# Twelve projection blocks in pairs, with seven products of summed operands in four of eight chunk pairs

## Chip, cores and metric

The kernel runs on one core of one Trainium2 chip. The metric is the device time of one execution in microseconds (us), and what is compared is the median of several runs of each kernel. In the profile the engines are PE (TensorE, the matmuls), PEld (its weight loads), DVE (VectorE), ACT (ScalarE), POOL (GpSimd) and SP (SyncE); a name with q (SPq, POOLq) is an engine's own queue of DMA issues and waits.

## The reference

Two transformer blocks in float32 over 256 tokens and a model width of 2048 run one after the other. The part that matters here is the first matrix product of the first block:

```
h    = rmsnorm(x, g_mix)            # 256 x 2048
proj = h @ w_in                     # w_in: 2048 x 10240
q_sb, k_sb, v_sb, q_ca, k_ca, v_ca, gate_sb, gate_ca = split(proj)
```

The first 6144 columns of `proj` are the queries, keys and values of 8 + 8 attention heads, the other 4096 two gates. Two kinds of attention over the heads follow, then output projections, a feed-forward part and the second block. The results are float32 and are held to float32 accuracy.

## The kernel before

**Units.** All weights come as one stream of 919 units. A unit is two chunks of 128 weight rows by 512 columns, placed side by side as 128 x 1024 float32 (512 KB). A block is 512 output columns for all 256 tokens (two token tiles of 128), so a block of `w_in` takes 8 units; stage `win` has 20 blocks, of which the first 12 are the heads' columns and the last 8 the gates'.

**Three terms.** Float32 accuracy is reached with the engine's faster float32r format: each operand is split into a high part and what is left over. For one unit ACT writes `w_hi` from `raw` (L1287), DVE writes `w_lo = raw - w_hi` (L1883), and PE adds x_hi·w_hi and x_lo·w_hi (L853) and x_hi·w_lo (L859) into a PSUM bank. Two chunks, two token tiles and three terms make 12 matmuls of 128 x 512 per unit (function `unit`).

**Rings.** `raw`, `w_hi` and `w_lo` each have 4 slots (`RING`), and the unit number picks the slot in all three. SP's queue asks for the load of unit u+4 when DVE has finished the low part of unit u (`lo_ready`, L407 to L410). ACT may split a unit when its load has landed (`raw_landed`) and PE has used the unit four before it (`unit_used`). ACT and DVE work three units ahead of PE (`LEAD`); each of these engines takes its instructions in the order in which they are written.

**Order in the stage.** Blocks use PSUM banks `acc[0:2]` and `acc[2:4]` in turn. At a block's end ACT scales its two banks by `rstd` into `tile[b]` (`scale_out`, L1339), which raises `sums_out`; POOL stores the tile to `d_in` in DRAM (L447). PE starts a block when the block two before it has been scaled. DVE has nothing but the low parts to do in the first 12 blocks.

**Heads.** Beside the last 8 blocks of `win` the attention runs, four heads per two blocks. POOL loads a head from `d_in` with four block-wise loads of queries and keys (L525) and one of values (L528), all counted on `at_loaded[j]`. In POOL's order the first four heads' loads stand behind the store of block 10, and the store of block 11 stands behind them:

```
store_tile(din_v, At(10), 0, sums_out, written(blk("win", 10)))
pool.wait_ge(tile_moved[1], 16 * (STORED["win"] + 5 + 1))
pool.wait_ge(tile_moved[0], 16 * (STORED["win"] + 6 + 1))
for j in range(4):
    load_head(j, None, At(j // 2))
store_tile(din_v, At(11), 1, sums_out, written(blk("win", 11)))
```

DVE waits for `at_loaded[0]` ahead of its first low part of that loop and turns queries and keys (L2021); PE waits for the turned ones (`at_qk`) ahead of the third unit of block 12 and multiplies them (L930).

**Beside the first blocks** POOL also builds the relative-position bias: it writes a skewed copy of 1.5 MB to DRAM (`d_skew`, L506) and loads it back (L509, L510).

Of the kernel before, what the change touches and what calls it, by code (L numbers as in the profile page):

```python
# [6 lines left out]
F32 = mybir.dt.float32  # L7
# [6 lines left out]
P = 128  # L14
# [42 lines left out]
for _n, _nb, _ub in STAGES:  # L57
    U0[_n], B0[_n] = _u, _b
    _u += (_nb or 1) * _ub
    _b += _nb  # L60
N_UNITS = _u
SPLIT_T = 4
AHEAD = 6
# [37 lines left out]
def program(nc, io, ctx):  # L101
# [61 lines left out]
    e_rows = place("e_rows", [8, H3], F32, T0 + 30 * K)  # L163
    bias = place("bias", [P, 8, H3], F32, T0 + 32 * K)

    gates = [place(f"gates{s}", [P, 2, TH, NBW], F32, WD + 64 * K + 8 * K * s) for s in range(2)]
# [122 lines left out]
    lo_ready = sem("lo_ready")  # L289
    unit_used = sem("unit_used")  # L290
    sums_out = sem("sums_out")
    tile_ready = sem("tile_ready")
# [16 lines left out]
    rstd_ready = sem("rstd_ready")  # L309
    zeroed = sem("zeroed")  # L310
    const_ready = sem("const_ready")
# [9 lines left out]
    e_built = sem("e_built")  # L321
    bias_in, bias_ready = sem("bias_in"), sem("bias_ready")

# [74 lines left out]
    def written(b):  # L398

        return b.times(1, 3)  # L400

    block = ctx.enter_context(nc.Block())


    @block.sync
    def _(sp):
        def load(u):  # L407
            sp.wait_ge(lo_ready, u.times(1, 1))
            sp.dma_start(raw[:, u.slot, :], stream[bass.ds(u.times(1), 1), :, :].rearrange("a p n -> p (a n)"))\
              .then_inc(raw_landed[u.slot], 16)  # L410
# [11 lines left out]
        with sp.Fori(0, N_UNITS // RING - 1) as i:  # L422
            for s in range(RING):
                load(At(RING + s, i, RING))
        for u in range(N_UNITS // RING * RING, N_UNITS):
            load(At(u))
# [10 lines left out]
    def _(pool):  # L437
# [17 lines left out]
        pool.dma_start(posi[:, :], io["positions"]).then_inc(tile_moved[0], 16)  # L455
        pool.memset(ident[:, :], 0.0).then_inc(zeroed, 1)
        pool.memset(past[:, :], 0.0).then_inc(zeroed, 1)
        pool.memset(expo[:, :], -0.5).then_inc(zeroed, 1)
        pool.wait_ge(zeroed, 1)
        pool.affine_select(out=ident[:, :], in_=ident[:, :], compare_op=ALU.not_equal, fill=1.0, base=0,  # L460
# [3 lines left out]
        for b in range(2):  # L464
# [7 lines left out]
                           pattern=[[1, P]], channel_multiplier=-1).then_inc(mask_ready, 1)  # L472
        pool.wait_ge(zeroed, 3)
        for at in (0, TOK):
# [37 lines left out]

        pool.memset(bias[0:CHUNK, :, CHUNK:P], NEG).then_inc(bias_ready, 1)
        pool.memset(bias[0:CHUNK, :, H3 - CHUNK:H3], NEG).then_inc(bias_ready, 1)
        din_v = halves(d_in)
# [219 lines left out]
        pool.memset(causal[:, :], 0.0).then_inc(mask_ready, 1)  # L735
        pool.wait_ge(mask_ready, 5)
        for at in (0, TOK):
# [104 lines left out]
    def _(pe):  # L842
# [69 lines left out]
        pe.wait_ge(const_ready, 1)  # L912
# [369 lines left out]
    def _(act):  # L1282
        def split(u):
# [3 lines left out]
            nc.scalar.activation(w_hi[:, u.slot, :], raw[:, u.slot, :], ACT.Copy).then_inc(hi_ready, 1)  # L1287

        def splits(stage, units, first, i, per, hook=None):
# [76 lines left out]
        def beside_mem(b, k):  # L1366
            if b == 0 and k + LEAD < 8:
                mem_high(k + LEAD)
            if (b, k) in ((0, 6), (0, 7), (1, 2), (1, 3)):
                n = ((0, 6), (0, 7), (1, 2), (1, 3)).index((b, k))  # L1370
                act.wait_ge(xin_landed[n % 2], 16 * (n // 2 + 1))
                square(xin[n % 2], 0, At(n), n or None)
            if (b, k) == (1, 6):
                mem_out(0)
            if b == 2:
                x_high(k)
            if (b, k) in ((3, 0), (3, 1), (3, 5), (3, 6)):
# [500 lines left out]
    def _(dve):  # L1878
        def split(u):
# [994 lines left out]
```

## Time and profile before

| | |
|---|---|
| median of 3 runs | 2628.5 us (2628.02 to 2628.66) |
| the profiled execution | 2629.57 us, of which its span is 2628.0 us |
| PE busy | 2616.2 us of the span, 12005 matmuls |
| DVE busy | 1567.4 us |
| ACT busy | 1355.2 us |
| mean granted clock of TensorE | 0.999 |

The span runs from the first to the last instruction; the 1.57 us beside it lie outside every engine's work. Busy time of an engine counts its instructions, not its waits.

### The profile page before, as it was taken

The page shows a single profiled execution, that of the slowest core. Times are in us where ns is not written, and L with a number is a line of the kernel's source. Part 1 is how long each engine was busy: PE and PEld are TensorE (multiplying, and loading weights), DVE is VectorE, ACT ScalarE, POOL GpSimd, SP SyncE. Part 2 cuts the span into 40 slices and gives each one's busy share as a digit, 9 for nine tenths or more (in the row PEclk, how much of TensorE's full clock was granted, in tenths as well). Part 3 has the DMA queues.
Part 4 walks back from the last instruction along what each step waited for, and adds up shares of the span by engine and source line. Part 5 has one row for each costly group of instructions (what it writes and reads, how often), then busy time and mean ns, then how long its engine had stood idle before and what let it go on. Part 6 is the DMA issues. An engine that isn't in the chain of part 4 may idle for free.

```text
span 2628.0 us, 35552 instructions
## 1 busy us (share of the span) xinstructions
PE 2616.2 (100%) x12005; PEld 2171.8 (83%) x12005; DVE 1567.4 (60%) x1830; ACT 1355.2 (52%) x1782; POOL 346.3 (13%) x542
## 2 busy tenths in 40 slices
PE   9999999999999999999999999999999999999998
PEld 7888888888888888888888888888878889888887
DVE  6444456667555555555555575445787855557864
ACT  6544455655444444444444555446667545554443
POOL 2100033211110000000000121001111010123300
PEclk9999999999999999999999999999999999999999
DMA  8876677678866767677766787667788887787875
GB/s 306 311 234 216 219 236 215 213 244 275 254 222 210 224 210 226 211 223 227 219 217 211 256 248 252 207 206 247 241 259 256 249 251 227 224 273 223 225 231 162
DMA packets 176792, 614.92 MB, mean 234 GB/s; under 512 B 23488, under 2 KB 26608, under 8 KB 176432
## 3 DMA queue, kind: packets, MB, share of 16 engines
q1 hardware_dynamic: 133920, 485.55, 56.9%
q0 software_dynamic: 38256, 124.22, 16.2%
q10 hardware_dynamic: 4512, 3.73, 0.5%
q8 instruction: 69, 1.13, 0.2%
q14 instruction: 35, 0.29, 0.0%
HBM read 560.93 MB, written 54.05 MB: 234 GB/s over the span
## 4 chain that ended last, share of the span: by engine, by line
PE 96%; ACT 1%; DVE 1%; DMA 1%; issue 0%; POOLq 0%; POOL 0%; SPq 0%; DVEq 0%; ACTq 0%
PE acc L853 61%; PE acc L859 31%; DMA raw<-stream 1%; ACT w_hi L1287 0%; PE ps_s L1230 0%; PE ps_s L1231 0%; DVE w_lo L1883 0%; DVE cv L2369 0%; ACT dec L1635 0%; PE ps_s L931 0%; PE ps_y L944 0%; PE ps_y L1042 0%; PE ps_s L1023 0%; PE turn L1125 0%; PE turn L1237 0%
## 5 line engine op out<-in xcount | busy, mean ns | idle before, releaser
L1883 DVE TENSOR_TENSOR w_lo<-raw,w_hi 128x1024 fp32r<-128x1024 f32 x918 | 1117.0, 1222 | 872.4 <-ACT w_hi L1287 865.4
L1287 ACT ACTIVATE w_hi<-raw 128x1024 fp32r<-128x1024 f32 x919 | 964.6, 1058 | 929.3 <-PE acc L859 811.9
L853 PE MATMUL acc<-w_hi,x_t_hi 128*128 128x512 f32 (+1 forms) x2400 | 948.7, 395 | 0.0
L853 PE MATMUL acc<-w_hi,x_t_lo 128*128 128x512 f32 (+1 forms) x2400 | 932.7, 389 | 0.0
L859 PE MATMUL acc<-w_lo,x_t_hi 128*128 128x512 f32 (+1 forms) x2400 | 640.1, 388 | 0.5 <-DVE w_lo L1883 0.5
L859 PEld LDWEIGHTS acc<-w_lo,x_t_hi 128*128 128x128 f32 x2400 | 450.2, 188 | 93.5 <-DVE w_lo L1883 1.6
L853 PEld LDWEIGHTS acc<-w_hi,x_t_lo 128*128 128x128 f32 x2400 | 450.8, 188 | 91.5 <-issue 1.9
L853 PEld LDWEIGHTS acc<-w_hi,x_t_hi 128*128 128x128 f32 x2400 | 450.7, 188 | 91.4 <-issue 1.9
L853 PE MATMUL acc<-w_hi,ff_t_hi 128*128 128x512 f32 x352 | 136.9, 389 | 0.0
L853 PE MATMUL acc<-w_hi,ff_t_lo 128*128 128x512 f32 x352 | 136.9, 389 | 0.0
L859 PE MATMUL acc<-w_lo,ff_t_hi 128*128 128x512 f32 x352 | 94.1, 389 | 0.0
L853 PE MATMUL acc<-w_hi,z_t_hi 128*128 128x512 f32 x224 | 87.3, 390 | 0.0
L853 PE MATMUL acc<-w_hi,z_t_lo 128*128 128x512 f32 x224 | 87.2, 389 | 0.0
L853 PEld LDWEIGHTS acc<-w_hi,ff_t_lo 128*128 128x128 f32 x352 | 66.1, 188 | 13.8
L859 PEld LDWEIGHTS acc<-w_lo,ff_t_hi 128*128 128x128 f32 x352 | 66.1, 188 | 13.8
L853 PEld LDWEIGHTS acc<-w_hi,ff_t_hi 128*128 128x128 f32 x352 | 66.0, 188 | 13.7
L447 POOL DMA_DIRECT2D d_x<-tile x16 | 11.6, 726 | 432.5 <-DVE tile L2141 274.7
L859 PE MATMUL acc<-w_lo,z_t_hi 128*128 128x512 f32 x224 | 59.9, 389 | 0.0
L603 POOL DMA_DIRECT2D d_h<-tile x11 | 8.0, 726 | 384.6 <-DVE tile L2166 384.6
L853 PE MATMUL acc<-w_hi,o_t_hi 128*128 128x512 f32 x144 | 56.5, 393 | 0.0
L853 PE MATMUL acc<-w_hi,o_t_lo 128*128 128x512 f32 x144 | 56.1, 389 | 0.0
L853 PE MATMUL acc<-w_hi,lat_t_hi 128*128 128x512 f32 x136 | 55.0, 404 | 0.0
(385 smaller groups left out, 2649.0 us busy)
## 6 DMA issues: line engine op xcount, KB each, us to landing
raw<-stream SPq DMA_DIRECT2D x919, 512.0 KB, 4.3
d_in<-tile POOLq DMA_DIRECT2D x20, 512.0 KB, 3.7
d_ev<-tile POOLq DMA_DIRECT2D x20, 512.0 KB, 4.5
d_x<-tile POOLq DMA_DIRECT2D x16, 512.0 KB, 4.1
r_b<-d_x POOLq DMA_DIRECT2D x64, 128.0 KB, 5.5
xin<-d_x POOLq DMA_DIRECT2D x16, 512.0 KB, 7.7
d_h<-tile POOLq DMA_DIRECT2D x14, 512.0 KB, 5.6
h_b<-d_h POOLq DMA_DIRECT2D x56, 128.0 KB, 4.2
```

The lines of the kernel that those rows point to most:

```text
L447: pool.dma_start(dst[:, :, bass.ds(b.times(NBW), NBW)], tile[slot][:, :, :])\
L603: pool.dma_start(halves(d_h), tile[0][:, :, :]).then_inc(cols_in, 16)
L853: nc.tensor.matmul(out, src[x][:, chunk + c, t * P:(t + 1) * P], w_hi[:, s, w], start=first and c == 0 and x == 0, stop=False)
L859: mm = nc.tensor.matmul(acc[2 * bank + t][:, 0:width], src[0][:, chunk + c, t * P:(t + 1) * P], w_lo[:, s, w], start=False, stop=last and ...
L1287: nc.scalar.activation(w_hi[:, u.slot, :], raw[:, u.slot, :], ACT.Copy).then_inc(hi_ready, 1)
L1883: nc.vector.tensor_tensor(w_lo[:, s, :], raw[:, s, :], w_hi[:, s, :].bitcast(F32), ALU.subtract).then_inc(lo_ready, 1)
```

## The change

The first 12 blocks of `win` become a stage of their own, `pairs`: two neighbouring blocks are done together, six times. For each of the eight chunk pairs k of a pair of blocks the weights are a 2 x 2 arrangement of 128 x 512 pieces (two chunks by two blocks), and so is the source (two token tiles by two chunks): eight products. Chunk pairs 0, 3, 6 and 7 stay "plain": two units, eight products. Chunk pairs 1, 2, 4 and 5 are "steps" in the manner of Strassen and Winograd: seven products of sums of the pieces. A step has four units: the first as loaded; the second of which only one half is used; and two that are made of weight sums (`t_w`, written by `weight_sums` on DVE, then split like a load). A pair has so 24 units, of which 16 are loaded, in the order plain 0, steps 1 and 2, plain 3, steps 4 and 5, plain 6 and 7.

The sums of the source (`s_w`, `s_hi`, `s_lo`) are made once, beside the stage before. Four of the seven products go to four PSUM banks `q`, the rest to the four banks `c` of the outputs; all eight banks are in use, and the two sets change places from pair to pair. After the last step of a pair ACT copies one bank and DVE adds up the others (`drain`); after the pair's last plain units DVE adds these to `c` (`closing`) and ACT scales the two tiles, the first after unit 22 and the second after unit 23. The rings of `raw` and of `w_hi`/`w_lo` are now counted apart. What POOL does is as before, with renumbered semaphores.

```
+STEPS = (1, 2, 4, 5)
+PAIR = []
+for _k in range(8):
+    PAIR += [("step" if _k in STEPS else "plain", _k, j) for j in range(4 if _k in STEPS else 2)]
...
     @block.sync
+        with sp.Fori(0, 3) as i:
+            for r in range(len(LOADS)):
+                n = LOADS[r - RING] - (2 * PU if r < RING else 0)
+                both = PAIR[n % PU][0] == "step" and PAIR[n % PU][2] == 0
+                sp.wait_ge(lo_ready, At(U0["pairs"] + n, i, 2 * PU).times(1, RING + 1 + both))
+                fetch(At(U0["pairs"] + r, i, len(LOADS)))
...
     @block.tensor
-        with pe.Fori(0, 6) as i:
-            for b in range(2):
-                pe.wait_ge(sums_out, blk("win", b, i).times(1, 1))
-                for k in range(8):
-                    source(TURN["x"], k)
-                    unit(At(U0["win"] + 8 * b + k, i, 16), x_t, UCH * k, b, k == 0, k == 7)
+        def products(u, todo):
+            pe.wait_ge(hi_ready, u.times(1, 1))
+            for a, half, out, first, _ in todo:
+                w = w_hi[:, u.slot, half * NBW:(half + 1) * NBW]
+                for x in range(2):
+                    nc.tensor.matmul(out[:, :], a[x], w, start=first and x == 0, stop=False)
+            pe.wait_ge(lo_ready, u.times(1, 1 + RING))
+            for a, half, out, _, last in todo:
+                mm = nc.tensor.matmul(out[:, :], a[0], w_lo[:, u.slot, half * NBW:(half + 1) * NBW],
+                                      start=False, stop=last)
+            mm.then_inc(unit_used, 1)
+        def step(u, n, k, c, q):
+            def s_of(j):
+                return s_hi[:, n, j, :], s_lo[:, n, j, :]
+            f, e = n == 0, n == len(STEPS) - 1
+            products(u, [(x_of(0, 2 * k), 0, q[0], f, e), (x_of(0, 2 * k + 1), 1, c[0][0], False, False)])
+            products(u + 1, [(s_of(3), 1, c[1][0], False, False)])
+            products(u + 2, [(s_of(0), 0, q[1], f, e), (s_of(2), 1, q[3], f, e)])
+            products(u + 3, [(s_of(1), 0, q[2], f, e), (x_of(1, 2 * k + 1), 1, c[0][1], False, False)])
+        def plain(u, k, c):
+            products(u, [(x_of(t, 2 * k + h), h, c[t], k == 0 and h == 0, k == 7 and h == 1)
+                         for h in range(2) for t in range(TH)])
...
     @block.scalar
-        with act.Fori(0, 6) as i:
-            for b in range(2):
-                splits("win", 8, 8 * b, i, 16)
-                scale_out(At(U0["win"] + 8 * b + 7, i, 16), b, At(STORED["win"], i, 1).times(16, 16), 1)
+                for n in range(PU):
+                    if n == STEP_AT[-1] + 2:
+                        summed(At(U0["pairs"] + PU * r + STEP_AT[-1], i, 2 * PU))
+                        nc.scalar.activation(v_w[:, 0, :], q[:, :], ACT.Copy).then_inc(w_act, 1)
...
+                for b in range(2):
+                    act.wait_ge(w_sum, At(S_SUMS + W_ALL * r + W_ALL - 1 + b, i, 2 * W_ALL).times(1))
+                    for t in range(TH):
+                        last = nc.scalar.activation(tile[b][:, t, :], tile[b][:, t, :], ACT.Copy, scale=rstd[:, 2 + t:3 + t])
+                    last.then_inc(sums_out, 1)
...
     @block.vector
+        def weight_sums(u, r, count):
+            dve.wait_ge(raw_landed[r.slot], r.landed())
+            dve.wait_ge(raw_landed[(r + 1).slot], (r + 1).landed())
+            dve.wait_ge(lo_ready, u.times(1, RING))
...
+            nc.vector.tensor_tensor(t1, b12, b11, ALU.subtract).then_inc(w_sum, 1)
+            nc.vector.tensor_tensor(t3, b22, b12, ALU.subtract).then_inc(w_sum, 1)
+            dve.wait_ge(w_sum, count.times(1, 1))
+            nc.vector.tensor_tensor(t2, t1, b22, ALU.subtract).then_inc(w_sum, 1)
+            dve.wait_ge(w_sum, count.times(1, 3))
+            nc.vector.tensor_tensor(t4, b21, t2, ALU.add).then_inc(w_sum, 1)
...
+        def drain(u, q, count, copied):
+            summed(u)
+            dve.wait_ge(w_act, copied)
+            nc.vector.tensor_tensor(v_w[:, 2, :], q[2][:, :], v_w[:, 0, :], ALU.add).then_inc(w_sum, 1)
...
+        def closing(u, c, b, stored, count):
+            summed(u)
...
+            for t in range(TH):
+                last = nc.vector.tensor_tensor(tile[b][:, t, :], c[2 * b + t][:, :], v_w[:, 2 * b + t, :], ALU.add)
+            last.then_inc(w_sum, 1)
...
-        with dve.Fori(0, 6) as i:
-            for b in range(2):
-                splits("win", 8, 8 * b, i, 16)
+                for n in range(PU):
+                    if n + LEAD - 1 in STEP_AT:
+                        m = STEP_AT.index(n + LEAD - 1)
+                        weight_sums(at(n + LEAD - 1), raw_of(PU * r + n + LEAD - 1, i), sums(4 * m))
+                    if n == STEP_AT[-1] + 5:
+                        drain(at(STEP_AT[-1] + 3), q, sums(W_FIRST), At(S_ACTS + r, i, 2).times(1, 1))
+                    if n == PU - 1:
+                        closing(at(PU - 2), c, 0, stored, sums(W_FIRST + 3).times(1))
+                    kind, _, j = PAIR[(n + LEAD) % PU]
+                    if j < 2:
+                        split_pair(at(n + LEAD), raw_of(PU * r + n + LEAD, i), kind == "step" and j == 1)
+                    else:
+                        split_made(at(n + LEAD), j - 2)
+                closing(at(PU - 1), c, 1, stored, sums(W_FIRST + 3).times(1))
```

## Rows read from the trace of the kernel before

**Rows 1.** The page: busy us, share of span and instructions of each engine.

```profile
PE 2616.2 (100%) x12005; PEld 2171.8 (83%) x12005; DVE 1567.4 (60%) x1830; ACT 1355.2 (52%) x1782; POOL 346.3 (13%) x542
```

**Rows 2.** Two stretches: busy us of five engines, then clock, DMA share, GB/s.

```profile
94.50:138.00 43.50, 43.50 (x193) 36.04 (x192) 21.89 (x20) 20.75 (x23) 6.93 (x10) 1.00 0.91 313
138.00:181.60 43.60, 43.60 (x194) 36.08 (x193) 19.68 (x17) 19.28 (x20) 1.43 (x2) 1.00 0.69 226
```

**Rows 3.** The timeline: first matmuls of two units, ACT and DVE beside.

```profile
219.86 0.39 PE L853 MATMUL acc<-w_hi,x_t_hi 128*128 128x512 f32 x1
220.06 1.06 ACT L1287 ACTIVATE w_hi<-raw 128x1024 fp32r<-128x1024 f32 x1 [1.66 <-PE acc L859]
221.16 1.23 DVE L1883 TENSOR_TENSOR w_lo<-raw,w_hi 128x1024 fp32r<-128x1024 f32 x1 [1.50 <-ACT w_hi L1287]
222.58 0.39 PE L853 MATMUL acc<-w_hi,x_t_hi 128*128 128x512 f32 x1
225.50 1.27 ACT L1339 ACTIVATE tile<-acc,rstd 128x512 f32<-128x512 f32 x2 [1.66 <-PE acc L859]
226.66 1.06 ACT L1287 ACTIVATE w_hi<-raw 128x1024 fp32r<-128x1024 f32 x1
```

**Rows 4.** The timeline of DVE, instructions back to back.

```profile
468.65 0.55 DVE L2041 SCALAR_TENSOR_TENSOR drop<-z_sb,keep 128x384 f32<-128x384 f32 x1
469.23 0.42 DVE L2045 TENSOR_TENSOR_SCAN left<-ones,drop 128x128 f32<-128x128 f32 x1
...
667.46 1.29 DVE L2141 TENSOR_TENSOR tile<-acc,xin 128x512 f32<-128x512 f32 x2 [0.34 <-PE acc L859]
668.67 1.21 DVE L1883 TENSOR_TENSOR w_lo<-raw,w_hi 128x1024 fp32r<-128x1024 f32 x1
```

**Rows 5.** Loads of the stream, 182 to 330 us, with landing times.

```profile
raw<-stream SPq DMA_DIRECT2D x55, 512.0 KB, 4.2
...
DMA to landing us min/median/max: 3.1/4.2/4.8
```

**Rows 6.** The timeline: three low parts, the load that the last frees.

```profile
100.53 3.50 DVE L1883 TENSOR_TENSOR w_lo<-raw,w_hi 128x1024 fp32r<-128x1024 f32 x3 [2.57 <-ACT w_hi L1287]
...
104.19 0.33 SPq L409 DMA_DIRECT2D raw<-stream  x1
```

**Rows 7.** Skewed copy at 95 to 138 us; the load issued at 107.0.

```profile
d_skew<-d_e POOLq DMA_DIRECT2D x1, 1536.0 KB, 13.4
...
L409 SPq DMA_DIRECT2D raw<-stream x1: 333/333/333, 107.0 to 107.0; - x1
...
DMA to landing us min/median/max: 10.2/10.2/10.2
```

**Rows 8.** Block 10's store, head 0's loads, its last landing, their users.

```profile
335.95 0.71 POOL L447 DMA_DIRECT2D d_in<-tile  x1 [20.78 <-ACT tile L1339]
340.55 2.33 POOL L525 DMA_DIRECT2D qk_b<-d_in  x4 [3.89 <-DMA d_in<-tile]
342.88 0.72 POOL L528 DMA_DIRECT2D v_h<-d_in  x1
...
DMA to landing us min/median/max: 5.9/5.9/5.9
...
355.58 0.70 DVE L2021 STREAM_TRANSPOSE qk_t<-qk_b 128x512 f32<-128x512 f32 x1
361.30 0.38 PE L930 MATMUL ps_s<-qk_t 128*128 128x128 f32 x2
```

**Rows 9.** Stretches at the end (clock third from the end); the first matmuls.

```profile
2618.00:2620.00 2.00, 1.49 (x7) 0.91 (x5) 0.62 (x2) 0.00 (x0) 0.00 (x0) 1.00 0.93 312
2622.00:2624.00 2.00, 0.00 (x0) 0.00 (x0) 1.28 (x3) 0.72 (x1) 0.18 (x1) 0.57 0.22 80
2624.00:2626.00 2.00, 0.00 (x0) 0.00 (x0) 0.00 (x0) 0.00 (x0) 0.00 (x0) 0.50 1.05 339
...
L902 PE MATMUL ps_s<-ones 128*128 128x256 f32 x12 | 5.5, 648 | 1.5 <-DVE ones L1957 1.5
```

More of the change, by code:

```diff
@@ L61 @@
 N_UNITS = _u
+U0["win"] -= 96
+B0["win"] -= 12
+STEPS = (1, 2, 4, 5)
+PAIR = []
+for _k in range(8):
+    PAIR += [("step" if _k in STEPS else "plain", _k, j) for j in range(4 if _k in STEPS else 2)]
+PU = len(PAIR)
+MADE = sum(kind == "step" and j >= 2 for kind, _, j in PAIR)
+STEP_AT = [PAIR.index(("step", k, 0)) for k in STEPS]
+PAIRS_END = U0["pairs"] + 6 * PU
+W_FIRST = 4 * len(STEPS)
+W_ALL = W_FIRST + 5
+LOADS = [n for n, (_, _, j) in enumerate(2 * PAIR) if j < 2]
 SPLIT_T = 4
@@ L406, in _, with fetch, load @@
     def _(sp):
-        def load(u):
+        def fetch(r):
+            sp.dma_start(raw[:, r.slot, :], stream[bass.ds(r.times(1), 1), :, :].rearrange("a p n -> p (a n)"))\
+              .then_inc(raw_landed[r.slot], 16)
+        def load(u, skipped=0):
             sp.wait_ge(lo_ready, u.times(1, 1))
-            sp.dma_start(raw[:, u.slot, :], stream[bass.ds(u.times(1), 1), :, :].rearrange("a p n -> p (a n)"))\
-              .then_inc(raw_landed[u.slot], 16)
+            fetch(At(u.k - skipped, u.i, u.per))
         def load_mem_c(n):
@@ L421, in _ @@
             load_mem_c(u + 1)
-        with sp.Fori(0, N_UNITS // RING - 1) as i:
+        with sp.Fori(0, U0["pairs"] // RING - 1) as i:
             for s in range(RING):
                 load(At(RING + s, i, RING))
-        for u in range(N_UNITS // RING * RING, N_UNITS):
-            load(At(u))
+        with sp.Fori(0, 3) as i:
[4 more added lines that the diff above has]
+                fetch(At(U0["pairs"] + r, i, len(LOADS)))
+        with sp.Fori(0, (N_UNITS - PAIRS_END) // RING) as i:
+            for s in range(RING):
+                load(At(PAIRS_END + s, i, RING), 6 * MADE)
+        for u in range(N_UNITS - (N_UNITS - PAIRS_END) % RING, N_UNITS):
+            load(At(u), 6 * MADE)
         out_v = halves(io["out"])
@@ new lines, in x_of @@
+        def x_of(t, chunk):
+            return tuple(h[:, chunk, t * P:(t + 1) * P] for h in x_t)
+        def products(u, todo):
[9 more added lines that the diff above has]
+            mm.then_inc(unit_used, 1)
@@ new lines, in plain @@
+        def plain(u, k, c):
+            products(u, [(x_of(t, 2 * k + h), h, c[t], k == 0 and h == 0, k == 7 and h == 1)
+                         for h in range(2) for t in range(TH)])
+        with pe.Fori(0, 3) as i:
+            for r in range(2):
+                c, q = (own, acc) if r == 0 else (acc, own)
+                c = (c[0:2], c[2:4])
+                pe.wait_ge(w_sum, At(S_SUMS + W_ALL * r, i, 2 * W_ALL).times(1, -2))
+                for n, (kind, k, j) in enumerate(PAIR):
+                    u = At(U0["pairs"] + PU * r + n, i, 2 * PU)
+                    if j == 0:
+                        source(TURN["x"], k)
+                    if kind == "plain":
+                        plain(u, k, c[j])
+                    elif j == 0:
+                        if k == STEPS[0]:
+                            pe.wait_ge(sums_out, B0["mem"] + 3 + 3)
+                            pe.wait_ge(w_sum, At(S_SUMS + W_ALL * r, i, 2 * W_ALL).times(1))
+                        step(u, STEPS.index(k), k, c, q)
@@ L1287, in split, with split_pair, split_made @@
             nc.scalar.activation(w_hi[:, u.slot, :], raw[:, u.slot, :], ACT.Copy).then_inc(hi_ready, 1)
+        def split_pair(u, r, half=0):
+            act.wait_ge(raw_landed[r.slot], r.landed())
+            act.wait_ge(unit_used, u.times(1, 1))
+            w = slice(half * NBW, UW)
+            nc.scalar.activation(w_hi[:, u.slot, w], raw[:, r.slot, w], ACT.Copy).then_inc(hi_ready, 1)
+        def split_made(u, j, count):
+            act.wait_ge(w_sum, count)
+            act.wait_ge(unit_used, u.times(1, 1))
+            nc.scalar.activation(w_hi[:, u.slot, :], t_w[:, j, :], ACT.Copy).then_inc(hi_ready, 1)
         def splits(stage, units, first, i, per, hook=None):
@@ L1394, in _ @@
         act.wait_ge(rstd_ready, 2)
[L1395 to L1398 removed]
+        with act.Fori(0, 3) as i:
+            for r in range(2):
+                q = acc[0] if r == 0 else ps_s
+                for n in range(PU):
+                    if n == STEP_AT[-1] + 2:
+                        summed(At(U0["pairs"] + PU * r + STEP_AT[-1], i, 2 * PU))
+                        nc.scalar.activation(v_w[:, 0, :], q[:, :], ACT.Copy).then_inc(w_act, 1)
+                    u = At(U0["pairs"] + PU * r + n + LEAD, i, 2 * PU)
+                    kind, k, j = PAIR[(n + LEAD) % PU]
+                    if j < 2:
+                        split_pair(u, raw_of(PU * r + n + LEAD, i), kind == "step" and j == 1)
+                    else:
+                        at = S_SUMS + W_ALL * r + 4 * STEPS.index(k) + 2 * (j - 1)
+                        split_made(u, j - 2, At(at, i, 2 * W_ALL).times(1))
+                for b in range(2):
[3 more added lines that the diff above has]
+                    last.then_inc(sums_out, 1)
         def log_keep(j, i):
@@ new lines, in source_sums @@
+        def source_sums(n):
+            dve.wait_ge(w_act, n + 1)
+            a11, a21, a12 = a_w[:, n, 0, 0:P], a_w[:, n, 0, P:TOK], a_w[:, n, 1, 0:P]
+            a22 = a_w[:, n, 1, P:TOK]
+            s1, s2, s3, s4 = (s_w[:, n, j, :] for j in range(4))
+            nc.vector.tensor_tensor(s1, a21, a22, ALU.add).then_inc(w_sum, 1)
+            nc.vector.tensor_tensor(s3, a11, a21, ALU.subtract)
+            dve.wait_ge(w_sum, 3 * n + 1)
+            nc.vector.tensor_tensor(s2, a11, s1, ALU.subtract).then_inc(w_sum, 1)
+            dve.wait_ge(w_sum, 3 * n + 2)
+            nc.vector.tensor_tensor(s4, a12, s2, ALU.add).then_inc(w_sum, 1)
@@ L1994, in beside_mem @@
                 x_low(k)
+            if b == 3 and k in range(len(STEPS)):
+                source_sums(k)
+            if b == 3 and k - 3 in range(len(STEPS)):
+                source_low(k - 3)
         for u in range(LEAD):
@@ L2010, in _, with at, sums @@
         norm(1, 8, 8)
-        with dve.Fori(0, 6) as i:
-            for b in range(2):
-                splits("win", 8, 8 * b, i, 16)
+        own = (ps_s, ps_y, turn[0], turn[1])
+        with dve.Fori(0, 3) as i:
+            for r in range(2):
+                c, q = (own, acc) if r == 0 else (acc, own)
+                def at(n):
+                    return At(U0["pairs"] + PU * r + n, i, 2 * PU)
+                def sums(n):
+                    return At(S_SUMS + W_ALL * r + n, i, 2 * W_ALL)
+                stored = At(STORED["win"] + r, i, 2).times(16, 16)
+                for n in range(PU):
[7 more added lines that the diff above has]
+                    kind, _, j = PAIR[(n + LEAD) % PU]
+                    if j < 2:
+                        split_pair(at(n + LEAD), raw_of(PU * r + n + LEAD, i), kind == "step" and j == 1)
+                    else:
+                        split_made(at(n + LEAD), j - 2)
+                closing(at(PU - 1), c, 1, stored, sums(W_FIRST + 3).times(1))
+        for s in range(RING):
+            dve.sem_inc(raw_landed[s], 16 * 6 * MADE // RING)
         def attend(p, i):
@@ L2843, in opened @@
         return np.concatenate([u[shared], u[16:]])
-    units = [tiles_of(mem), tiles_of(win),
+    ahead = [16 * p + 8 * b + k for p in range(6) for k in range(8) for b in range(2)]
+    win = tiles_of(win)
+    units = [tiles_of(mem), win[ahead], win[96:],
              np.stack([sb, ca], axis=1).reshape(-1, P, UW),
```

74 lines of the change are left out of this document (59 added, 15 removed).

## The prediction

> **What bounds the kernel now.** I read the page first: PE is busy for 2616.2 of 2628.0 us, VectorE for 60% [rows 1]. So the end is set by the number of matmuls, as long as nothing else becomes late. The windows of the stage that is changed say the same at closer range: in 43.5 us, two blocks, PE has no idle time and VectorE works for 19.7 to 21.9 us [rows 2]. From the timeline I took the prices. PE starts a unit of 12 matmuls every 2.72 us, 0.2267 us each [rows 3]. Two blocks cost 192 x 0.2267 = 43.5 us, which is the stage's pace. Last I looked at what must arrive before PE may go on: the stream's loads, and at the stage's end the first heads.
>
> **What is removed.** A step has 7 products instead of 8, and a product takes 3 matmuls. Four steps in six pairs save 72 matmuls, 72 x 0.2267 = 16.3 us. A pair then takes PE 180 x 0.2267 = 40.8 us.
>
> **What VectorE gets.** Its prices are the distances from start to start in a full queue. Three low parts of 1024 end 3.50 us after the first began [rows 6], and one takes 1.23 [rows 3]; the spacing is (3.50 - 1.23) / 2 = 1.14 us. Two additions of 512, which read PSUM, take 1.29 us together and the next instruction starts 1.21 us after the first, so the spacing is 0.605 and one lasts 0.685 [rows 4]. I take the same price for 512 from SBUF. An instruction that waits for the result of the one before starts 0.03 us after that one's end (468.65 + 0.55 to 469.23) [rows 4], 0.11 more than the spacing.
>
> A pair has 20 instructions of 1024 (8 units of the plain chunk pairs, 3 per step) and 28 of 512 (per step the half unit and four sums, then 4 in the drain, 4 in the closings). Six of them wait for their predecessor's result (one per step, two in the drain). That makes 20 x 1.14 + 28 x 0.605 + 6 x 0.11 = 40.4 us of work, against 20 before. PE needs 40.8. VectorE has nothing left over, so each wait of its own counts.
>
> Such a wait is in the new order. Both loads of a step are freed only after its half unit's low part, because the sums read them until then. Take the second step of a double one. From the start of that low part to the next load's high part at VectorE: 0.685 (the low part) + 0.16 (end of a low part, 104.03, to the next issue, 104.19) [rows 6] + 4.2 (issue to landing) [rows 5] + 1.10 (ScalarE's start to VectorE's) [rows 3] = 6.15 us. In the meantime VectorE has 0.605 + 4 x 1.14 = 5.17 us of work: it idles 1.0 us. This happens twice in a pair, ahead of step 4 (loads freed by step 2) and ahead of chunk pair 7's two units (freed by step 5). The second of those two loads I expect to land 1.6 us after the first: 226 GB/s at a DMA share of 0.69 [rows 2] is 328 GB/s when always busy, 512 KB in 1.6 us. That is 0.45 us more than VectorE's 1.14. The period of a pair is so 40.4 + 1.0 + 1.0 + 0.45 = 42.9 us, and PE waits 2.1 us in each, 12.6 us in six. Bounds: with the fastest landing of 3.1 us [rows 5] the idle times vanish and PE waits nothing; with the slowest, 4.8, each grows by 0.6 and the six pairs cost 20. I take the median.
>
> The Trainium skill ("DMA: Bandwidth & Descriptors", section "Anatomy of one DMA — SWDGE (gpsimd) path") gives a load about 2.0 us plus its bytes at 436 GB/s, an estimate of 3.2 us for 512 KB, on GpSimd's path; these loads are on SP's. By it the 12.6 us would be almost nothing. The trace has it as a minimum, 3.1, and 4.2 as a median.
>
> **The first pair** meets other traffic. The skewed copy (1.5 MB) takes 13.4 us to land, and a load issued at 107.0 took 10.2 us [rows 7], landing at 117.2. The stage starts at 94.5 [rows 2]. Step 4's loads are asked for when step 2 is half prepared, at about 108, into the same traffic. PE gets to step 4 after 5.44 + 2 x 4.76 + 5.44 = 20.4 us and a small wait, near 116. Landing plus 1.10 us is 118.3: 2 us late. The second load's low part then comes after a low part, four sums and itself (1.14 + 2.53 + 0.685), at 122.7, when PE with those 2 us lost wants it near 120.2: 2.5 more. Of 4.5 us some 1.0 is in the pair's 2.1 already: 3.5 us. Bounds: 0 (a quieter queue) and 6 (the whole of 10.2 - 4.2).
>
> **The end of the stage.** Block 12 needs banks that hold the last pair's first output. After the half unit's low part of step 5, PE has 13 + 48 matmuls: 0.7 + 13.8 = 14.5 us. VectorE has, in its order, 5.17, idle 1.0, 1.14, idle 0.45, 1.14, the drain 2.6, two low parts 2.28, the closing 1.29, together 15.1; ScalarE's scaling adds 1.3 (two activations of 512, 1.27) [rows 3]. PE waits 1.9 us. Bounds 0 and 3.
>
> **The heads.** Before, block 10's store was issued at 335.95, head 0's loads at 340.55 to 342.88, and the last of them landed 5.9 us later, at 348.8 [rows 8]; the users came at 355.58 and 361.30, because block 11's 21.8 us lay between. Now block 10 and block 11 finish together, as one pair. The same chain of POOL, 348.8 - 335.95 = 12.85 us, starts when PE starts block 12, and then come the transposition (0.70) and a tenth for the waits. PE wants it after two units, 5.44 us: it waits 8.2 us, I take 8. Behind VectorE's wait stand its next low parts; they are done sooner than PE needs them. Bounds: 5.4 (all landings 3.1 us) and 8.5.
>
> **The clock.** In the stage before, PE never stands still [rows 2]. At the kernel's end PE stops at 2619.5; the granted clock is 1.00 up to 2620, 0.57 in 2622 to 2624 and 0.50, the 1.2 GHz level, from 2624 [rows 9]. So it may fall during the wait. How long PE then runs at the low level no row shows directly; the first matmuls, from idle, average 648 ns over 5.5 us [rows 9]. Half speed for that long would lose 2.75 us. Bounds 0 and 2.75; I take 2, nearer the upper, since that row is the one start from idle.
>
> **At nothing** stand the sums of the source (20 small instructions of VectorE and 12 of ScalarE beside the stage before, where both have half their time free, as in the stretch next to it [rows 2]; without that cover some 6 us), ScalarE's splits (20 of 1.06 us [rows 3] and nine smaller ones, under 28 of 41 us per pair), the two tile stores that now come together (a tile is wanted again a whole pair later), and PE's extra waits on arrived semaphores.
>
> **Sum.** -16.3 + 12.6 + 3.5 + 1.9 + 8 + 2 = +11.7 us. The profiled execution took 2629.57 us: 2641.3. The median of the runs lies 1.07 lower, at 2628.5: 2640 us, 0.45% slower.
>
> **Rivals.** *VectorE keeps up.* Loads come back in 3.1 to 3.2 us, the idle times in its queue vanish, and the pairs and the hand-over cost nothing: 2640 - 12.6 - 1.9 = 2625.5 us, not slower. It decides from 40.8 us per pair, that is, if the three idle times together stay under 0.4 us. For it speaks the minimum of 3.1; against it the median, and that loads now come in twos. *The heads are in time.* If head 0 landed within 4.6 us of the store's issue, that wait and the clock's loss go: 2640 - 10 = 2630 us. Against it: a store and a load, one after the other, at 3.1 us each already take longer. *VectorE's instructions don't overlap.* Then each costs its duration, 1.23 and 0.685, plus 0.03: per pair 20 x 0.12 + 22 x 0.11 = 4.8 us more, 29 in six: 2669 us. The Trainium skill ("VectorE: DVE Perf Modes", section "The DRAIN you can't avoid") says that the next instruction does not start until the pipeline has emptied. The rows show starts 0.605 apart for instructions that last 0.685 [rows 4], so I give it little. That the seven products are not made is excluded: the new loop lists them.
>
> **Chances.** Forecast 0.80, VectorE keeps up 0.09, heads in time 0.04, no overlap 0.03, something else 0.04. By 0.2%, 5.3 us, a measurement of this kernel can tell a change: the same is 2623.2 to 2633.8. The first rival, 2625.5 by some 4 us either way, lies mostly there and partly below; the second lies there; the forecast's lower tail reaches in. Faster 0.05, same 0.14, slower 0.81. For the range I add the bounds as if independent, about 8 down and 9 up, and reach down to the second rival: 2629 to 2651.
>
> **What would show it.** Right: PE has 72 matmuls less; VectorE is over 90% busy from the first pair to the sixth; PE's waits in the stage end with the low part of a step's half unit, about 1 us each; one wait of some 8 us ahead of L930's first use, with POOL's head loads behind it and VectorE standing before its transposition; the clock below 1.00 only there. Wrong: PE without idle time within the pairs, raw loads that land in 3 us, or head 0 turned before PE's third unit of block 12.

## The result and the profile after

The changed kernel takes 2634.94 us (median of 10 runs, 2631.69 to 2641.51) against 2629.05 (2628.02 to 2630.54) for the kernel before on the same chip: a ratio of 1.0026, 95% interval 1.0017 to 1.0035. It is 5.9 us slower, and the interval lies clear of 1; 11.5 were forecast. The profiled execution took 2636.38 us, with a span of 2634.8, 6.8 more than before.

The page's line of engines, beside [rows 1]:

```profile
PE 2607.7 (99%) x11933; PEld 2158.8 (82%) x11933; DVE 1699.5 (64%) x2042; ACT 1401.0 (53%) x1848; POOL 344.8 (13%) x542
```

The 72 matmuls are gone. The next view is the windows, cut at the first matmul of each pair and of block 12 (columns as in [rows 2]):

```profile
94.77:141.23 46.46, 43.74 (x182) 34.47 (x180) 40.95 (x50) 25.72 (x31) 6.31 (x9) 0.96 0.85 277
141.23:183.33 42.10, 41.43 (x181) 33.53 (x180) 40.59 (x49) 26.00 (x31) 1.45 (x2) 1.00 0.66 225
183.33:225.47 42.14, 41.47 (x182) 33.54 (x181) 40.68 (x49) 26.10 (x31) 1.43 (x2) 1.00 0.66 225
...
309.69:352.47 42.78, 41.59 (x181) 33.35 (x180) 41.39 (x50) 26.66 (x31) 1.43 (x2) 1.00 0.64 223
352.47:380.00 27.53, 19.71 (x79) 15.93 (x79) 12.10 (x18) 12.61 (x18) 13.54 (x22) 0.81 0.70 204
```

A pair needs 40.8 us of PE. The first takes 46.46, the next four 42.1 each, the last 42.78; VectorE is busy for 40.6 of 42.1 us. Together the pairs take 257.7 us, 12.9 above 6 x 40.8.

PE's waits from 90 to 380 us (total, times, longest):

```profile
PE ps_s L1013 <- DVE qk_t L2237: 7.8, 1, 7.8
PE turn L968 <- DVE w_lo L2011: 3.6, 6, 1.9
PE acc L968 <- DVE w_lo L2011: 2.0, 6, 0.3
PE acc L892 <- ACT tile L1518: 0.5, 1, 0.5
PE acc L965 <- ACT w_hi L1377: 0.4, 1, 0.4
```

The timeline of PE at one of the waits for `w_lo`:

```profile
195.12 0.39 PE L965 MATMUL turn<-w_hi,s_lo 128*128 128x512 f32 x1
195.84 0.50 PE L968 MATMUL turn<-w_lo,s_hi 128*128 128x512 f32 x1 [0.33 <-DVE w_lo L2011]
196.18 0.40 PE L965 MATMUL acc<-w_hi,s_hi 128*128 128x512 f32 x1
```

An idle time shown as 0.33 costs more: starts that are 0.2267 apart otherwise are 0.72 apart, so 0.5 us is lost here, and about 0.15 more in the next dozen matmuls. This happens twice in a pair, at the half unit of the second step of each double (a double is two steps in a row; the second ones are steps 2 and 5), and gives the 1.3 us.

The heads, in the timelines of POOL, DVE and PE, beside [rows 8]:

```profile
352.64 0.71 POOL L486 DMA_DIRECT2D d_in<-tile  x1 [38.60 <-ACT tile L1518]
360.15 2.33 POOL L564 DMA_DIRECT2D qk_b<-d_in  x4 [6.80 <-DMA d_in<-tile]
362.47 0.72 POOL L567 DMA_DIRECT2D v_h<-d_in  x1
...
365.18 0.71 DVE L2237 STREAM_TRANSPOSE qk_t<-qk_b 128x512 f32<-128x512 f32 x1 [11.88 <-DMA v_h<-d_in]
...
366.02 0.79 PE L1013 MATMUL ps_s<-qk_t 128*128 128x128 f32 x2 [7.82 <-DVE qk_t L2237]
...
368.32 0.63 PE L892 MATMUL acc<-w_hi,x_t_hi 128*128 128x512 f32 x1
368.75 0.63 PE L892 MATMUL acc<-w_hi,x_t_lo 128*128 128x512 f32 x1
```

The first q·k starts 4.7 us later than the 361.30 of [rows 8], with 16.3 us less of PE's work ahead of it: 21.0 us of waits, 12.9 in the pairs and 8.1 here. Behind the wait the matmuls start 0.43 apart until 370.4, with a granted clock of 0.50, the 1.2 GHz level:

```profile
365.00:370.00 5.00, 3.98 (x10) 3.25 (x11) 4.04 (x5) 1.31 (x3) 5.00 (x9) 0.50 0.61 140
```

From q·k to the end of the span it is 2268.8 us, against 2628.0 - 361.30 = 2266.7: 2.1 us for the clock, which fits the 4.4 us (366.02 to 370.4) that PE worked at half speed. The account closes: -16.3 + 12.9 + 8.1 + 2.1 = +6.8.

### The profile page after: what moved, and what is told of

Its sections match the earlier page's. It is cut to its first block, busy times and chain, and to the rows that moved or that the text cites. A ratio compares the mean times of both kernels' runs of the same rounds, so it can differ in the third digit from the quotient of the medians.

```text
span 2634.8 us, 35886 instructions
## 1 busy us (share of the span) xinstructions
PE 2607.7 (99%) x11933; PEld 2158.8 (82%) x11933; DVE 1699.5 (64%) x2042; ACT 1401.0 (53%) x1848; POOL 344.8 (13%) x542
## 4 chain that ended last, share of the span: by engine, by line
PE 91%; DVE 3%; ACT 2%; issue 2%; DMA 2%; POOL 0%; DVEq 0%; SPq 0%; POOLq 0%; ACTq 0%
PE acc L892 54%; PE acc L898 27%; PE acc L965 2%; DMA raw<-stream 1%; PE acc L968 1%; PE turn L965 1%; DVE cv L2584 1%; PE ps_s L965 1%; PE ps_y L965 1%; PE turn L968 1%; ACT w_hi L1370 1%; ACT w_hi L1377 0%; DVE w_lo L2004 0%; DVE w_lo L2011 0%; PE ps_s L1313 0%
## 5 line engine op out<-in xcount | busy, mean ns | idle before, releaser
L2004 DVE TENSOR_TENSOR w_lo<-raw,w_hi 128x1024 fp32r<-128x1024 f32 x822 | 999.5, 1222 | 723.4 <-ACT w_hi L1370 716.2
L1370 ACT ACTIVATE w_hi<-raw 128x1024 fp32r<-128x1024 f32 x823 | 863.5, 1058 | 803.4 <-PE acc L898 696.8
L892 PE MATMUL acc<-w_hi,x_t_hi 128*128 128x512 f32 (+1 forms) x2016 | 800.5, 397 | 0.5 <-ACT tile L1518 0.5
L892 PE MATMUL acc<-w_hi,x_t_lo 128*128 128x512 f32 (+1 forms) x2016 | 784.1, 389 | 0.0
L898 PE MATMUL acc<-w_lo,x_t_hi 128*128 128x512 f32 (+1 forms) x2016 | 537.5, 388 | 0.5 <-DVE w_lo L2004 0.5
L898 PEld LDWEIGHTS acc<-w_lo,x_t_hi 128*128 128x128 f32 x2016 | 378.2, 188 | 78.9 <-DVE w_lo L2004 1.7
L892 PEld LDWEIGHTS acc<-w_hi,x_t_hi 128*128 128x128 f32 x2016 | 379.2, 188 | 77.4 <-issue 2.9
L892 PEld LDWEIGHTS acc<-w_hi,x_t_lo 128*128 128x128 f32 x2016 | 379.4, 188 | 76.7 <-issue 1.9
L1377 ACT ACTIVATE w_hi<-raw 128x512 fp32r<-128x512 f32 (+1 forms) x96 | 89.2, 947 | 43.5 <-DMA raw<-stream 32.3
L2011 DVE TENSOR_TENSOR w_lo<-raw,w_hi 128x512 fp32r<-128x512 f32 (+1 forms) x96 | 102.9, 1086 | 6.7 <-ACT w_hi L1377 4.7
```

The costliest lines, as they stand in the source:

```text
L892: nc.tensor.matmul(out, src[x][:, chunk + c, t * P:(t + 1) * P], w_hi[:, s, w], start=first and c == 0 and x == 0, stop=False)
L898: mm = nc.tensor.matmul(acc[2 * bank + t][:, 0:width], src[0][:, chunk + c, t * P:(t + 1) * P], w_lo[:, s, w], start=False, stop=last and ...
L1377: nc.scalar.activation(w_hi[:, u.slot, w], raw[:, r.slot, w], ACT.Copy).then_inc(hi_ready, 1)
L2004: nc.vector.tensor_tensor(w_lo[:, s, :], raw[:, s, :], w_hi[:, s, :].bitcast(F32), ALU.subtract).then_inc(lo_ready, 1)
L2011: nc.vector.tensor_tensor(w_lo[:, u.slot, w], raw[:, r.slot, w], w_hi[:, u.slot, w].bitcast(F32), ALU.subtract).then_inc(lo_ready, 1)
```

## The experiments

All ratios are to the kernel before, with the 95% interval; the sizes of pairs are windows of the profiled runs, cut as above.

**The heads' blocks not in the last pair.** The pairs of blocks (8, 9) and (10, 11) change places.

```
+        store_tile(din_v, At(10), 0, ..., written(blk("win", 8)))
+        store_tile(din_v, At(11), 1, ..., written(blk("win", 9)))
...
+        for j in (0, 2, 3):
+            load_head(j, None, At(j // 2))
+        pool.wait_ge(sums_out, written(blk("win", 10)))
+        load_head(1, None, At(0))
+        store_tile(din_v, At(8), 0, ...); store_tile(din_v, At(9), 1, ...)
-    ... for p in range(6) ...
+    ... for p in (0, 1, 2, 3, 5, 4) ...
```

> The last pair of blocks is exchanged with the one before it, so that blocks 10 and 11 are stored 43 us earlier; heads 0, 2 and 3 are loaded then, and only head 1, whose place in memory is used until the last step, is loaded when PE starts the first gate block. The theory of the heads: PE's wait of 7.8 us ahead of the first q.k and the 10 us at the low clock behind it go, 8 + 2.2 us: 2634.9 - 10 = 2625 us, a little below the kernel before. The rival, that what stands behind that wait (VectorE's low parts, which were done while PE stood still) takes its place: 2631 to 2635 us, with new waits of PE in the first gate block.

Measured: 2627.17 us, 0.9994 (0.9984 to 1.0003); 7.8 us below the changed kernel. The wait is gone. PE's timeline has the first q·k without idle time before it:

```profile
361.53 0.38 PE L1018 MATMUL ps_s<-qk_t 128*128 128x128 f32 x2
```

and so has the window from the start of the first gate block:

```profile
355.98:381.19 25.21, 25.21 (x119) 21.01 (x119) 17.70 (x27) 16.82 (x24) 6.87 (x12) 1.00 0.72 238
```

PE is busy throughout, and the clock stays at 1.00. The rest of the 10 us was lost in this profile's pairs: the first took 48.6 us instead of 46.5, and the last, beside the heads' loads, 44.3 instead of 42.8.

**Sums earlier in the same queue.**

```
-                    if n + LEAD - 1 in STEP_AT:
...
+                    for m, ahead in ((0, -1), (1, 0), (2, -1), (3, 0)):
+                        if n + LEAD + ahead == STEP_AT[m]:
+                            weight_sums(at(STEP_AT[m]), raw_of(PU * r + STEP_AT[m], i), sums(4 * m))
```

> The four weight sums of the second step of each double stand one place earlier in VectorE's order, ahead of the low part of the step's first unit instead of behind it. Nothing else is changed, and VectorE has as much work as before. Theory of the ring: twice in a pair the chain from the slot that PE frees over ScalarE's high part, VectorE's low part, four sums and the half unit's low part takes 5.5 us where PE has 4.8 us of work; with the sums out of it it takes 3 us, so the waits ahead of the half units of steps 2 and 5 vanish, some 1.4 us per pair: 2634.9 - 7 = 2628 us. The rival of the prediction, that VectorE's queue is full and its idle time comes from loads that land late: the sums would wait for the same loads, and nothing is gained: 2635 us or above.

Measured: 2637.57 us, 1.0035 (1.0022 to 1.0049), slower still. The windows give 42.48 us for a pair instead of 42.1. The waits moved from the half unit to the first unit's low part of the same steps, on other banks:

```profile
PE ps_s L968 <- DVE w_lo L2011: 3.2, 6, 0.5
PE acc L968 <- DVE w_lo L2011: 2.2, 4, 0.5
```

The theory as it stood, a chain of dependent instructions that the sums only lengthen, falls. The reason is in the timelines of VectorE and ScalarE in the changed kernel, at a first double:

```profile
188.01 1.22 DVE L2017 TENSOR_TENSOR w_lo<-t_w,w_hi 128x1024 fp32r<-128x1024 f32 x1
190.07 1.23 DVE L2017 TENSOR_TENSOR w_lo<-t_w,w_hi 128x1024 fp32r<-128x1024 f32 x1 [0.84 <-ACT w_hi L1383]
191.43 1.23 DVE L2011 TENSOR_TENSOR w_lo<-raw,w_hi 128x1024 fp32r<-128x1024 f32 x1
192.57 0.68 DVE L2028 TENSOR_TENSOR t_w<-raw 128x512 f32<-128x512 f32 x1
...
195.10 0.69 DVE L2011 TENSOR_TENSOR w_lo<-raw,w_hi 128x512 fp32r<-128x512 f32 x1
...
188.97 1.06 ACT L1383 ACTIVATE w_hi<-t_w 128x1024 fp32r<-128x1024 f32 x1 [1.17 <-PE turn L968]
190.33 1.58 ACT L1377 ACTIVATE w_hi<-raw 128x1024 fp32r<-128x1024 f32 x2 [0.30 <-PE ps_s L968]
```

VectorE idles 0.84 us for a slot of the ring (ScalarE may not write a unit's high part until PE has used the unit four before it). From 190.07 to the half unit it has no pause but some 0.2 us at 191.43, behind a high part that also waited for PE. In this run, what was put earlier in that stretch made the first unit's low part late. From the slot's release (188.95) to the third matmul of the half unit, due at 195.35, PE has 6.4 us of work, 29 matmuls of which none belongs to a plain chunk pair. ScalarE takes the first 1.1 us, VectorE needs 5.8 until its half unit is done at 195.84: 0.5 us are missing.

**Three steps instead of four, none behind another.**

```
-STEPS = (1, 2, 4, 5)
+STEPS = (1, 3, 5)
```

> Three single steps (chunk pairs 1, 3 and 5) instead of four in twos: 18 matmuls more in all. A pair takes PE 186 x 0.2267 = 42.2 us. Theory of the ring: a step behind two plain units has 8 us of PE's work to be prepared in, no wait is left in pairs 2 to 6, and the stage takes 6 x 42.2 + 0.5 = 253.5 us and what the first pair's traffic costs, 1 to 3, against 257.7: 2634.9 - 2.5 = 2632 us (2631 to 2634), with VectorE at 36 of 42 us. The rival, that every step costs a wait of its own: 3 x 0.7 us per pair would stay, 2640 us. The wait for the heads stays in both.

Measured: 2627.42 us, 0.9994 (0.9985 to 1.0003). No wait for `w_lo` is left, not even in the first pair, which took 41.68 us here. Windows of the first two pairs:

```profile
94.84:136.52 41.68, 41.68 (x184) 34.19 (x183) 35.66 (x42) 24.33 (x27) 6.35 (x9) 1.00 0.89 297
136.52:178.00 41.48, 41.48 (x184) 34.35 (x183) 38.41 (x45) 25.25 (x29) 1.45 (x2) 1.00 0.72 248
```

The expectation miscounted: three steps save 9 of a pair's 192 matmuls, so a pair has 183, not 186, and takes 183 x 0.2267 = 41.5 us. With that its 2632 us become 2628, so the run is what the theory of the ring expects and not better.

**Three steps, two of them behind each other**, `STEPS = (1, 2, 5)`: the same work of every engine in another order.

> Three steps, but two of them behind each other (chunk pairs 1, 2 and 5 instead of 1, 3 and 5); PE has the same 186 matmuls per pair, VectorE the same work, 36 of 42 us. If the cost lies in a double, the wait of 0.5 us and the slow matmuls behind it stay once in each pair: 42.8 us per pair, 2627.4 + 6 x 0.65 = 2631 us. If it is VectorE's share of the whole pair that counts, there is room for it: 42.2 us per pair and 2627.4 us, as with three single steps.

Measured: 2631.20 us, 1.0010 (1.0001 to 1.0019), 3.8 us above the three single steps. The second pair, in the windows:

```profile
138.66:180.79 42.13, 41.80 (x184) 34.23 (x183) 37.98 (x44) 25.43 (x29) 1.45 (x2) 1.00 0.70 236
```

That is 42.13 - 41.48 = 0.65 us for one double, half of the 1.3 for two. (The 186 matmuls and 42.8 us of the expectation are again 183 and 42.1; the difference of 0.65 is the same.)

**Half of the weight sums left out.**

```
-            nc.vector.tensor_tensor(t3, b22, b12, ALU.subtract).then_inc(w_sum, 1)
-            nc.vector.tensor_tensor(t2, t1, b22, ALU.subtract).then_inc(w_sum, 1)
...
-            nc.vector.tensor_tensor(t4, b21, t2, ALU.add).then_inc(w_sum, 1)
+            nc.vector.tensor_tensor(t3, b22, b12, ALU.subtract).then_inc(w_sum, 3)
```

> Leaves out two of the four weight sums of every step (the second made unit reads the first one's sums, so its products are not the reference's). Loads, matmuls and the order of the rings are as in the changed kernel; VectorE has 8 x 0.605 + 4 x 0.11 = 5.3 us less per pair. If VectorE's queue in the double (5.7 us of work between the slot that PE frees and the half unit's low part, where PE has 5.0) is what PE waits for, 1.3 us less there end the waits of pairs 2 to 5 altogether: pairs of 40.8 us, 2634.9 - 6.5 = 2628 us, and 2627 if the first pair profits too. The rival, that the ring or the loads alone hold PE, whatever VectorE has to do: 42.1 us per pair, 2635 us.

Measured: 2629.50 us, 0.9998 (0.9989 to 1.0007). Loads and rings are as they were, and pairs 2 to 5 take 40.85 us without a wait, the last 41.3; the first took 47.8. The third pair:

```profile
183.37:224.22 40.85, 40.85 (x181) 33.73 (x180) 35.85 (x41) 25.62 (x30) 1.43 (x2) 1.00 0.68 230
```

**Sums in a buffer of their own, made in the idle time.**

```
+    t_w = [place(f"t_w{s}", [P, 2, UW], F32, at) for s, at in enumerate((T0 + 20 * K, WD + 8 * K))]
...
+                    for m, ahead in ((0, -1), (1, 1), (2, -1), (3, 1)):
+                        if n + LEAD + ahead == STEP_AT[m]:
+                            weight_sums(at(STEP_AT[m]), raw_of(PU * r + STEP_AT[m], i), sums(4 * m), m)
```

> The weight sums have a second buffer, and the sums of the second step of each double stand ahead of the low part of the last unit of the step before, where VectorE idles for 0.84 us because PE has not yet freed a slot of the ring. VectorE has the same work. Theory of the ring (VectorE may not run more than four units ahead of PE, and a unit of three matmuls fills a slot like one of twelve, so that behind that idle time it has 5.7 us of work and PE 6.1 less the 1.1 of ScalarE): with four sums of 2.5 us taken out of that stretch the waits of 0.5 us ahead of the half units of steps 2 and 5 and the slow matmuls behind them go, 1.3 us per pair: 2634.9 - 6.5 = 2628.5 us. The rival, that VectorE's 40.4 us of work per pair and its waits for loads set the pace: the pair stays above 41.5 us, and the gain is under 3 us: 2632 to 2635 us.

Measured: 2633.71 us, 1.0017 (1.0008 to 1.0026). In the windows the middle pairs took 41.3 to 41.5 us:

```profile
185.13:226.61 41.48, 41.12 (x181) 33.68 (x180) 40.63 (x49) 26.25 (x30) 1.43 (x2) 1.00 0.67 228
```

The wait of the first double is gone; that of the second moved on to a made unit of step 4, about 0.5 us. VectorE then stands still for under 1 us of 41.5. So filling the idle time at the ring brought back half of the cost; what is left agrees with the rival, that VectorE's 40.4 us of work set the pace. The first pair took 49.1 us in this profile, which ate most of the gain.

**The first pair: the skewed copy alone moved ahead.**

```
+            if b == 0:
+                pool.wait_ge(bias_in, 16)
+                pool.dma_start(bass.AP(d_skew.tensor, ...), ...)
...
```

> GpSimd writes the skewed copy of 1.5 MB some 60 us earlier, beside the stage ahead of the pairs. If its traffic is what makes the first pair's loads late, PE's wait of 2 us there and the drop of the clock behind it go, and the first pair takes as long as the others (42.7 instead of 43.7 us) or less: 2634.9 - 1 to 3 = 2632 to 2634 us. The rival, that the first pair waits for the ring like the others, and that the copy makes the stage before it late instead: 2635 to 2637 us.

Measured: 2635.15 us, 1.0021 (1.0012 to 1.0031), no change. The copy was issued at 73.6 us instead of 102.7, so 29 us earlier and not 60. The clock did not fall, but the first pair still took 46.1 us: the bias was now read back at 100.6 us instead of 114.5, and its 1.5 MB took the place of the copy. The run removed half of the traffic and so told little.

**The whole chain of the bias moved behind the first pair's stores.**

```
+        for b in range(2):
+            store_tile(din_v, At(b), b, sums_out, written(blk("win", b)))
         pool.wait_ge(e_built, 3)
...
```

> GpSimd builds the bias, the skewed copy and its loads back, 1.5 MB each, behind the stores of the first pair, so beside the second pair. If this traffic is what costs the first pair 4.3 us more than the others, that loss moves to the second pair: the first takes 42.1 us, the second some 46, and the time stays at 2635 us. If the first pair is late for another reason (a start with nothing prepared), it stays at 46 us and the second grows or not: 2635 to 2639 us.

Measured: 2634.57 us, 1.0023 (1.0014 to 1.0032). Windows of the first three pairs:

```profile
94.49:137.74 43.25, 41.49 (x181) 33.53 (x180) 42.28 (x52) 27.39 (x32) 2.28 (x3) 1.00 0.68 229
137.74:182.66 44.92, 41.77 (x181) 33.41 (x180) 40.17 (x49) 25.47 (x29) 5.69 (x8) 1.00 0.86 279
182.66:224.78 42.12, 41.45 (x182) 33.53 (x181) 40.82 (x49) 26.24 (x31) 1.45 (x2) 1.00 0.65 226
```

The loss moved with the traffic: the first pair is 3.2 us shorter, the second 2.8 longer. What stays in the first, 1.1 us over the others, is a longer wait at step 2's half unit; where that comes from the run does not show.

**Combinations.** The two buffers and the exchanged pairs:

> The second buffer of weight sums and the exchanged last pairs together. If the two are independent, their gains add: 2634.9 - 7.8 - 6.5 = 2620.6 us, faster than the kernel before by 0.3%. If the pairs become bound by loads or VectorE in place of the ring, only the heads' part is left: 2627 us.

Measured: 2625.34 us, 0.9987 (0.9978 to 0.9996). The wait for the heads is gone and the middle pairs take 41.3 to 41.6 us, but the first took 48.5.

Three single steps and the exchanged pairs:

> Three single steps and the exchanged last pairs. The wait for the heads and the clock's loss together are 9.2 us in the kernel with three steps, and the pairs have no other wait: 2627.4 - 9 = 2618.5 us. If the head's loads beside the last pair make that pair late, as in the run with four steps (2.2 us there): 2621 us.

Measured: 2618.12 us (2617.18 to 2619.0), 0.9958 (0.9944 to 0.9971): 10.8 us faster than the kernel before and 16.8 faster than the changed one, with fewer products saved, 54 matmuls instead of 72. All of PE's waits from 90 to 420 us are these:

```profile
PE turn L973 <- DVE w_lo L2016: 0.8, 1, 0.8
PE ps_s L970 <- ACT w_hi L1382: 0.8, 1, 0.8
PE acc L897 <- ACT tile L1523: 0.3, 1, 0.3
```

## Why the prediction was right, and where it was too high

**Direction and the terms that held.** Slower, because the waits outweigh 16.3 us of matmuls. That saving is measured: a pair without waits takes 40.85 us. The heads were priced at 8 us and cost 8.1, by the chain named: store at 352.64, last load's user at 365.18, 12.5 us where 12.85 were taken. So close an agreement is in part luck. The store took 6.9 us to land instead of 4.0, and the last load 2.6 instead of 5.9:

```profile
L486 POOL DMA_DIRECT2D d_in<-tile x1: 710/710/710, 352.6 to 352.6; - x1
DMA to landing us min/median/max: 6.9/6.9/6.9
...
L567 POOL DMA_DIRECT2D v_h<-d_in x1: 722/722/722, 362.5 to 362.5; - x1
DMA to landing us min/median/max: 2.6/2.6/2.6
```

The clock behind them was priced at 2 and cost 2.1. The run with exchanged pairs shows that both hang on that one wait.

The direction is partly luck too. The waits at steps 2 and 5 cost 6 x 1.3 = 7.8 us; without them the account above would come to -1.0, about the time before. The prediction had such waits, but for a reason that did not occur.

**The term that was mis-sized is VectorE's queue in the pairs**, 12.6 us, 2.1 in each pair. The place in which it shows was right (the low part of a step's half unit, VectorE over 90% busy), but pairs 2 to 5 lose 1.3 each, and the working that gave 2.1 failed. It let VectorE idle twice for 1.0 us and once for 0.45, for loads that a step's half unit frees late and that then take 4.2 us to land, the median of the stage. That median is the step that failed. It is 4.0 in the changed kernel, but the two loads of each pair on which the sum rests, the first that steps 2 and 5 free, landed in 3.2 to 3.3 us in all of pairs 2 to 6. In the third pair:

```profile
L435 SPq DMA_DIRECT2D raw<-stream x1: 333/333/333, 196.0 to 196.0; - x1
DMA to landing us min/median/max: 3.2/3.2/3.2
...
L435 SPq DMA_DIRECT2D raw<-stream x1: 333/333/333, 211.6 to 211.6; - x1
DMA to landing us min/median/max: 3.3/3.3/3.3
```

By the prediction's own sum 0.685 + 0.16 + 3.2 + 1.10 = 5.15 us, against 5.17 of work: VectorE need not idle for them, the lower of its bounds. Its waits in pairs 2 to 6 are these alone:

```profile
DVE w_lo L2017 <- ACT w_hi L1383: 4.4, 5, 1.0
DVE w_lo L2011 <- ACT w_hi L1377: 0.2, 1, 0.2
```

Some 0.9 us per pair, and behind ScalarE's high part of a made unit, which waits for a slot of the ring, not for a load (the row at 188.97 above). The prediction looked only at the ring of the loads. The other, of `w_hi` and `w_lo`, counts units, and a half unit of 3 matmuls fills a slot like one of 12; in a double PE therefore has little work in the four slots that VectorE may be ahead. The working also placed VectorE's idle times ahead of step 4 and chunk pair 7; the one that the view shows lies in step 1, ahead of its second made unit. What was right is that VectorE's work is nearly all of a pair: with half of the sums left out the waits of pairs 2 to 5 end, and with the idle time filled, a pair still takes 41.3 to 41.5. VectorE was not over 90% busy in the first pair, though: 40.95 of 46.46 us, 88%.

**The first pair** was priced at 2.1 + 3.5 = 5.6 us and lost 46.46 - 40.8 = 5.7. The mechanism was right: step 4's loads met the skewed copy, and ScalarE stood 5.53 us for the first of them:

```profile
115.22 1.06 ACT L1377 ACTIVATE w_hi<-raw 128x1024 fp32r<-128x1024 f32 x1 [5.53 <-DMA raw<-stream]
...
120.72 0.50 PE L968 MATMUL turn<-w_lo,s_hi 128*128 128x512 f32 x1 [1.95 <-DVE w_lo L2011]
```

Its parts were not as priced, so that their sum fits is luck: one wait of 2.1 us instead of two, two of 0.5 to 0.6, and a fall of the clock (0.54 from 121 to 124 us) that cost 1.7, which I had expected only at the heads. Between runs this pair varies most: with four steps and the bias beside it, it took 46.1 to 49.1 us, with three single steps 41.7 and 44.1.

**The hand-over** to block 12 was priced at 1.9 and cost 0.7. Without the idle times of 1.0 and 0.45 us, which did not occur, its sum gives 0.45, and that is what the runs with half of the sums and with three steps lose here.

Together the pairs were priced at 12.6 + 3.5 + 1.9 = 18.0 us and cost 12.9; these 5.1 us, less 0.2 for the heads and the clock, are the difference between 11.7 and 6.8.

**Rivals.** *VectorE keeps up* (2625.5): its condition, the loads that count back in 3.2 us, was met, yet VectorE was late, for the other ring's sake. The run with half the sums shows what keeping up is worth: 2629.5, with a first pair that lost 7.0 us. *The heads in time* (2630) has its measurement in the exchanged pairs, 2627.2. *No overlap on VectorE* (2669) is excluded: in VectorE's timeline above the fourth instruction starts 1.14 us after one that lasts 1.23. The prediction took only half of the rule: the Trainium skill ("VectorE: DVE Perf Modes", section "The DRAIN you can't avoid") adds that a next instruction that is not held starts earlier. These rows agree with that addition.

**Open.** Why the first pair was 2.0 to 2.6 us longer with the exchanged pairs, the two buffers, and both, than in the changed kernel wasn't separated from chance (each is one profile); in these profiles it takes back part of what the other pairs gained. No run changed the length of the ring itself: that its four slots hold VectorE back is read from the timelines and agrees with what the doubles cost.

## What to carry to other kernels

A median over all loads of a stage need not be the time of the one that a wait hangs on: here 4.2 us were taken and 3.2 were met. When products are traded for sums, look at the densest stretch and not at the mean: the seven-product steps fitted VectorE's time per pair, but two in a row left PE 0.5 us short each time, and three apart (41.5 us a pair) beat four in twos (42.1). Count a ring in work and not in slots: a unit of a quarter of the matmuls makes the same number of slots a shorter lead. And before fusing two blocks, ask who waits for the first of them: what used to be hidden behind the second block's 21.8 us (here a store and a load of 12.5 us) comes out in the open, unless the order of the blocks is changed too.

## What the runs showed of the hardware that was not expected

- In the first pair the granted clock fell to 0.50, the 1.2 GHz level, behind a wait of PE of 1.95 us; with waits of 0.5 us, twice in each later pair, it stayed at 1.00. The length of a wait alone does not settle it: in the run with sums in a buffer of their own the clock stayed at 1.00 behind a wait of 1.95 us (at 121.07) and fell behind one of 2.13 (at 125.99).
- After a wait of half a microsecond PE's matmuls start 0.23 to 0.24 us apart instead of 0.2267 for about a dozen of them, with the granted clock shown as 1.00.
- Six loads of the stream, issued from 100 to 112 us beside the skewed copy, took 4.9 to 8.6 us to land (median 7.6); loads of the same size later in the stage took 3.1 to 5.6 (median 4.0). Of the two loads that step 2 or step 5 frees, issued 0.5 us apart, the first took 3.2 to 3.3 us and the second 3.9 to 4.2.
